# Three edits around a one-core two-block model: when the first weights are asked for, when the low-rank weights are asked for, and who does the last combination

**Profiler page.** One profiled execution on the slowest core, in us unless ns is written; L12 is line 12 of the kernel. 1 busy time (PEld: TensorE's weight loads), 2 busy tenths in 40 slices (PEclk: granted clock), 3 DMA queues, 4 the chain that ended last, 5 costly groups with the idle time before them and its releaser, 6 DMA issues. The chain is left out here.

```text
span 3451.5 us, 79808 instructions
## 1 busy us (share of the span) xinstructions
PE 2999.9 (87%) x34143; PEld 2293.8 (66%) x34143; DVE 1340.6 (39%) x2528; ACT 894.3 (26%) x1656; POOL 283.1 (8%) x361
## 2 busy tenths in 40 slices
PE   7998889999898799999987798965799898899875
PEld 5765567878773678787855577744367866677753
DVE  3244434332455443322173322211578544322222
ACT  3244422121335222212262210000443333101001
POOL 1013310000303000000000000000210430000000
PEclk9989999999999899999997999987799999999987
DMA  7423223323325243242212989998212214999996
GB/s 201 102 74 147 99 49 98 97 76 107 85 61 203 71 110 87 75 117 86 66 63 108 426 342 387 420 426 356 95 55 81 57 35 159 426 405 424 424 426 280
DMA packets 375788, 639.16 MB, mean 185 GB/s; under 512 B 90436, under 2 KB 327665, under 8 KB 339449
## 3 DMA queue, kind: packets, MB, share of 16 engines
q1 hardware_dynamic: 350025, 601.98, 47.9%
q10 hardware_dynamic: 21264, 23.88, 2.0%
q0 software_dynamic: 4256, 9.68, 0.8%
HBM read 611.06 MB, written 24.38 MB: 184 GB/s over the span
## 5 line engine op out<-in xcount | busy, mean ns | idle before, releaser
L1951 PE MATMUL moe_ps<-moe_ring,moe_scratch 128*32 128x128 f32 x12928 | 421.9, 287 | 138.5 <-DMA moe_ring<-in_moe_w_gu 88.7
L1951 PEld LDWEIGHTS moe_ps<-moe_ring,moe_scratch 128*32 128x32 f32 x12928 | 385.5, 116 | 183.3 <-issue 111.3
L212 PE MATMUL ffn_in_ps<-ffn_xhi,ffn_in_whi 128*128 128x512 f32 x704 | 280.3, 398 | 8.5 <-DVE ffn_xlo L408 8.5
L2142 DVE TENSOR_TENSOR moe_scratch<-moe_scratch,moe_ps 128x64 f32<-128x64 f32 x204 | 54.8, 268 | 593.3 <-ACT moe_scratch L2011 593.3
L213 PE MATMUL ffn_in_ps<-ffn_xlo,ffn_in_whi 128*128 128x512 f32 x704 | 280.0, 398 | 0.0
L214 PE MATMUL ffn_in_ps<-ffn_xhi,ffn_in_wlo 128*128 128x512 f32 x704 | 279.6, 397 | 0.0
L1935 PE MATMUL moe_ps<-xT,moe_hot 128*32 128x256 f32 x3296 | 226.8, 401 | 16.8 <-issue 16.8
L1961 PE MATMUL moe_ps<-moe_ring,moe_scratch 128*32 128x256 f32 x3232 | 211.0, 381 | 10.4 <-issue 10.0
L1935 PEld LDWEIGHTS moe_ps<-xT,moe_hot 128*32 128x32 f32 x3296 | 136.7, 115 | 67.6 <-issue 31.6
L2011 ACT ACTIVATE moe_scratch<-moe_ps 128x64 f32<-128x64 f32 x204 | 44.8, 223 | 510.5 <-PE moe_ps L1951 457.7
L1961 PEld LDWEIGHTS moe_ps<-moe_ring,moe_scratch 128*32 128x32 f32 x3232 | 131.0, 111 | 67.3 <-issue 17.8
(11 more groups left out here) (733 smaller groups left out, 5659.2 us busy)
## 6 DMA issues: line engine op xcount, KB each, us to landing
moe_ring<-in_moe_w_gu SPq DMA_DIRECT2D x128, 2048.0 KB, 23.9
moe_ring<-in_moe_w_down SPq DMA_DIRECT2D x64, 2048.0 KB, 24.2
ffn_came<-in_ffn_w_in SPq DMA_DIRECT2D x88, 512.0 KB, 5.0
na_modw<-in_ada_w SPq DMA_DIRECT2D x6, 4096.0 KB, 13.6
rga_modw<-in_ada_w SPq DMA_DIRECT2D x16, 1024.0 KB, 6.3
expert_rows<-moe_y ACTq DMA_DIRECT2D x408, 32.0 KB, 6.5
da_in_w<-in_attn_w_qkv SPq DMA_DIRECT2D x12, 1024.0 KB, 5.2
ro_w<-in_rw_w_rkv SPq DMA_DIRECT2D x24, 512.0 KB, 3.7
```

Source lines behind the costliest of these rows:

```text
L212: nc.tensor.matmul(ps[0:width, slot * tiles + o], high, xhi[:, k], start=(k == 0), stop=False)
L1951: last = nc.tensor.matmul(psGU[j * BLK:(j + 1) * BLK, a], xbT[:, k], cols[:, j], start=(k == 0), stop=(k == KD - 1))
L2142: V.tensor_tensor(h[:, a].rearrange("p (m i) -> p i m", m=2), gated[:, a].rearrange("p (i m) -> p i m", m=2), psGU[:, a, HD:P].rearrange(" ...
```

**Starting point.**

| | us |
|---|---|
| median of 3 runs | 3458.35 |
| lowest, highest | 3456.77, 3459.23 |
| the profiled execution's own time | 3453.25 |
| its span in the profile | 3451.5 |
| TensorE busy | 2999.9 (87%) |
| VectorE, ScalarE, GpSimd busy | 1340.6 (39%), 894.3 (26%), 283.1 (8%) |
| mean granted TensorE clock | 0.935 |

**Computes.**

```
mod = silu(c) @ ada_w[0] + ada_b[0]                       # start: shift and scale of the first norm
hh  = rms_norm(x, norm1_g[0]) * (1 + sc1) + sh1;  proj = hh @ nsa_w_in
...
x   = layer_norm(alpha * x + moe(x), ln2_g[0], ln2_b[0])   # top of the RWKV stage
a   = sigmoid(a0 + (xa @ a1) @ a2);  w = ... tanh(xw @ w1) @ w2
...
out = layer_norm(alpha * x + moe(x), ln2_g[1], ln2_b[1])   # the end of the kernel
```

**Patch.**

1. In `constants` SyncE asks for the first weights once the second of eight modulation loads has landed, not the fifth; seven blocks of them, not six, are split there, so one and not two is left for the next block of the program.
2. In `rwkv_operands` SyncE waits for the two gathers of the last chunk before it asks for the low-rank weights.
3. In `combine_and_store` ScalarE first copies the rows of xT into `done`, in the order of the features, and TensorE reads them from there. For the first three chunks VectorE stops after the reciprocal; ScalarE multiplies by it and GpSimd adds the bias. The fourth chunk is finished by VectorE in two halves as before.

```diff
-            sp.wait_ge(m_loaded[KD // 2], 16)
+            sp.wait_ge(m_loaded[1], 16)
             early.load(sp)
...
-        early = EarlyWeights(B, "nsa_in", x_scope, KD, 2 * P, loads, head=6)
+        early = EarlyWeights(B, "nsa_in", x_scope, KD, 2 * P, loads, head=7)
...
+            for c in range(TC - 1):                                   # GpSimd, behind the gathers
+                pool.wait_ge(scaled, c + 1)
+                nc.gpsimd.tensor_tensor(done[:, c], done[:, c], bias[:], ALU.add).then_inc(biased, 1)
...
             for c in range(TC - 1):                                   # SyncE
-                sp.wait_ge(finished, c + 1)
+                sp.wait_ge(biased, c + 1)
                 sp.dma_start(B.out[0, c * P:(c + 1) * P, :], done[:, c]).then_inc(stored, 16)
             for h in range(2):
-                sp.wait_ge(finished, TC + h)
+                sp.wait_ge(finished, h + 1)
...
             def scaled_rows(c):                                       # TensorE
-                rows = B.xT[:, :, c * P:(c + 1) * P].rearrange("p b (k i) -> p b i k", k=4)
+                pe.wait_ge(x_ordered, c + 1)
                 for h in range(2):
-                    nc.tensor.matmul(ps[:, c, h * SEQ:(h + 1) * SEQ].rearrange("p (b i k) -> p b i k", b=4, k=4), scaled_ident[:], rows[:, 4 * h:4 * h + 4],
-                                     start=True, stop=False)
+                    cols = slice(h * SEQ, (h + 1) * SEQ)
+                    nc.tensor.matmul(ps[:, c, cols], scaled_ident[:], done[:, c, cols], start=True, stop=False)
...
             for c in range(TC):                                       # ScalarE
+                nc.scalar.activation(done[:, c].rearrange("p (b i k) -> p b i k", b=KD, k=4), B.xT[:, :, c * P:(c + 1) * P].rearrange("p b (k i) -> p b i k", k=4),
+                                     ACT.Copy).then_inc(x_ordered, 1)
+            for c in range(TC):
                 act.wait_ge(centre_ready, c + 1)
...
+                if c < TC - 1:
+                    act.wait_ge(inverted, c + 1)
+                    act.wait_ge(gained, c + 1)
+                    nc.scalar.activation(done[:, c], done[:, c], ACT.Copy, scale=one(rstd, c)).then_inc(scaled, 1)
...
             def finish(c, parts):                                     # VectorE
                 dve.wait_ge(rooted, c + 1)
                 nc.vector.reciprocal(one(rstd, c), one(root, c)).then_inc(inverted, 1)
+                if c < TC - 1:
+                    return
...
                 if s == 2:                                            # SyncE, rwkv_operands
+                    for k in range(2):
+                        sp.wait_ge(got[k][LAST], 16)
                     for dst, name in ((a1, "rw_a1_2"), (w1, "rw_w1_2")):
```

More of the change, by code:

```diff
@@ L2170, in combine_and_store @@
         got = [[B.sem(f"{N}e_got{k}{c}") for c in range(TC)] for k in range(2)]
-        rows_loaded, ident_ready, diag_ready, weighed, summed, centre_ready, squared, rooted, inverted, gained, finished, stored = (
-            B.sem(N + "e_" + x) for x in ("rows_loaded", "ident_ready", "diag_ready", "weighed", "summed", "centre_ready", "squared", "rooted", "inverted", "gained", "finished", "stored"))
+        rows_loaded, ident_ready, diag_ready, weighed, summed, centre_ready, squared, rooted, inverted, gained, scaled, biased, x_ordered, finished, stored = (
+            B.sem(N + "e_" + x) for x in ("rows_loaded", "ident_ready", "diag_ready", "weighed", "summed", "centre_ready", "squared", "rooted", "inverted", "gained", "scaled", "biased", "x_ordered", "finished", "stored"))
         block = st.enter_context(nc.Block())
```

**After the run.** Run time stayed within half a per cent, down by 0.21%.

The changed kernel took 3449.07 us (median of 9 runs, 3446.17 to 3458.28), the kernel before 3458.35 us (median of 9, 3453.23 to 3463.74). The two medians lie 9.3 us apart. The ratio on record is 0.9979 with a 95% interval of 0.9969 to 0.9989: 7.3 us faster (0.0021 x 3458.35), somewhere between 3.8 and 10.7.

The account below looks back on a forecast made before the run. The prediction took three short serial chains, outside the expert and dense loops that fill the 3451.5 us span, to reach the end. Savings of 3.4, 1.6 and 1.5 us sum to 6.5, giving about 3452 us, range 3448 to 3456.5.

Parts of the forecast that it names:

- The last combination, forecast at 3.4 us: Last combination: ordering rows on ScalarE and sharing the last pass of three chunks should save 3.4 us.
- the pace of the first chunks: Last combination: TensorE's strided read, 3.65 us for four instructions against 1.90 contiguous, paces the first chunks at about 5.5 us each.
- the new pace of all chunks: Last combination: ScalarE, with a squaring and a scaling in each chunk, about 3.3 us with the root between, becomes the pace.
- The two closing half passes: End of the last combination: VectorE's two closing half passes should come at about 3442.6 us instead of 3446.36.
- what is given back behind them: End of the last combination: the third chunk's store, behind GpSimd, runs into the last ones, costing 0.4 us.
- The low-rank weights, forecast at 1.6 us: Normalising the rows: waits of 0.63 and 0.79 us for gathers sharing DMA engines, and some tenths later; 1.6 us saved.
- ScalarE's own work cap the gain: Normalising the rows: ScalarE's own work limits what asking later for the low-rank weights can win to 1.6 us.
- The start, forecast at 1.5 us: Program start: about 1 us from earlier first weights, plus some 0.5 us in the next block from seven early splits.
- interleaved, the last megabyte should land near 36.6: Program start: the last modulation megabyte, interleaved with the first weights, lands near 36.6 us; about 1 us saved.
- The seventh block split early: Program start: seven blocks instead of six split early should save some 0.5 us in the next block.
- The forecast way to slower: TensorE at half clock in the last combination, GpSimd holding stores, modulation weights late: 3460 us; slower had chance 0.04.

**Why the prediction was right or wrong.**

The forecast was 3452 us, 6.5 us saved; 7.3 (3.8 to 10.7) were measured. Two of its three terms came true in kind, one did not. Their errors (some 0.5 us too much for the end, 1.2 too little for the low-rank weights, 1.35 too much for the start) largely cancelled, so that the total fits is in part luck.

The main cause. The gain comes from two places. In the last combination TensorE no longer reads its residual rows strided: with that part alone the stage took 31.26 us instead of 33.90, and with everything 31.11. At the top of the RWKV stage the gathers no longer share the DMA engines with one megabyte of low-rank weights: with that part alone 28.06 us instead of 30.05, and 2.8 us in the mean of the profiled kernels with and without it. The low-rank weights were still in time for their first use. For the end, the four kernels with the old combination took 34.15 us in the mean (33.90, 34.23, 34.28, 34.17), so the change is worth 3.0 there. The first product comes 0.15 us sooner (mean of 45.09, 45.01 and 45.00 against 45.10, 45.18, 45.20 and 45.26). The sum, 6.0 us, lies inside the measured interval. The remaining 1.3 us is not told from chance.

The last combination, forecast at 3.4 us, measured 2.8 in the two profiles and 3.0 against the mean.
- TensorE's strided read was forecast as the pace of the first chunks: right, at 5.2 us a chunk and not 5.5, as the groups of instructions overlap (3432.81 - 3427.60). Four instructions took 1.88 us, not 3.65, and in the changed kernel VectorE's first joining passes, which add the second gathered row, stood 3.4 us apart, not 5.2. They still waited for TensorE, 0.57 and 0.64 us. ScalarE, forecast as the new pace of all chunks, held up only the last one, where VectorE stood idle for 0.81 us until the root. The Trainium skill, "SBUF — State Buffer", section "Door 1: The DMA port swizzle", says that SBUF has lines of 16 bytes and that each access that crosses to a new line pays a penalty. The old read took floats that lie 128 bytes apart, and the trace agrees, at about twice the time.
- The two closing half passes, with which VectorE finishes the last chunk, were forecast 3.8 us sooner and came 4.46 us sooner: 2.68 with the rows in order alone, and 1.78 more with the last passes handed over.
- The term that was mis-sized is what is given back behind them, forecast at 0.4 us. It was 1.67: from the start of the closing halves to the end of the span 6.81 us (3451.8 - 3444.99), against 5.14 before. One us of it is the halves themselves, 2.40 us instead of 1.41, and the other 0.7 the stores. GpSimd's addition for the third chunk runs from 3443.37 to 3446.17 us, and the first half, which started at 3444.99, took 1.74 us instead of 0.75. Without that addition the halves took 1.42 us and the stage 29.71.
- Handing the last passes of three chunks to ScalarE and GpSimd therefore brought nothing that can be told from chance: 0.15 us on top of the ordered rows, less than the 0.35 us by which the first joining pass differs between the two profiles, and a loss of 0.8 to 1.0 us by itself (34.94 us against 34.15 in the mean and 33.90 in the kernel before). The forecast had it as a source of the gain.

The low-rank weights, forecast at 1.6 us, measured 1.9 in the two profiles and 2.8 in the mean: right in kind, too small in size. The forecast read one execution, and that was a mild one. Its waits for gathers add up to 1.6 us; in another kernel with the same code there, 5.3 us of waits (0.51, 0.45, 1.88, 1.89 and 0.59 us) made the stretch 33.99 us long. The new order takes all of them away. The forecast had ScalarE's own work cap the gain at 1.6 us, and that was too low even for the two profiles: the first gathered row also came 0.25 us sooner (7.32 us after the first weight request, not 7.57).

The start, forecast at 1.5 us, measured 0.15: wrong. The failing step is "interleaved, the last megabyte should land near 36.6", which took an early request for an early transfer. Asked for at 16.7 us, the weights were split at 37.74 us as before, and the copy and the turn of the modulation row waited behind them on ScalarE and VectorE as before. What the runs showed in its place is an exchange of packet for packet. From 17 to 32 us, while ScalarE's queue carried the modulation weights, it moved 796 packets with 5.82 MB, and SyncE's queue moved 784 packets with only 0.22 MB: its packets are of some 280 bytes, where ScalarE's are of some 7 KB. From 32 to 34 us, with ScalarE's queue nearly dry, SyncE's queue moved 0.45 MB. The Trainium skill, "DMA: Bandwidth & Descriptors", section "Queues, rings and completion order", states that a queue's descriptors are consumed in order on each DMA engine, and that an engine turns from one queue to the next packet by packet. The trace agrees with it.

The vector rows ahead of the weights on SyncE's queue, the last of which TensorE gets at 27.49 us (27.32 before), can have played only the smaller part. From 28 to 32 us they were through, and the queue still moved only 0.06 MB. At one packet of 256 bytes for each of ScalarE's 796, I estimate that the weights would have moved about 0.2 of their 1.05 MB by 32 us even at the head of their queue. With the same early request on GpSimd's queue, where the packets are of some 3 KB, the split began at 33.93 us, but the last modulation load came at 38.28 instead of 34.23, and the first product stood at 44.81, 0.3 us sooner than before. No run kept the small packets and took the rows away, so that part rests on the packet counts. The DMA engines are busy throughout from 14 to 34 us (a share of 1.05, before and after), so an order of requests trades one load against the other.

The seventh block split early moved work inside the same chain. The two early splits grew from 1.48 and 1.76 us to 1.70 and 2.03, and the modulation row was ready 0.46 us later (41.41 against 40.95). The two late splits shrank from 0.63 and 0.69 us to 0.42 and 0.43, and the first product stood at 45.09 us, where it was at 45.10.

The forecast way to slower, TensorE at half clock in the last combination, did not come: there its four instructions took 1.88 us, in the changed kernel and with the ordered rows alone.

**What to carry to other kernels.**

Asking for a load sooner helps only where the bytes can move sooner: look at how busy the DMA engines are, at how large its packets are beside those of the other queues, and at what its own queue holds ahead of it. Prefer to ask later for what is needed late, since that frees both. Before a pass is handed to GpSimd, list VectorE's passes with both operands in SBUF that will run beside it; here the one just before the end cost 1.4 us (31.11 against 29.71 without it). A change worth 0.2% is measured in its own stretch, and one execution of the kernel before can flatter or hide a wait.

**What the runs showed of the hardware that was not expected.**

- GpSimd and VectorE nearly exclude each other. In the changed kernel VectorE's gain pass started at 3442.03 us beside an addition of GpSimd that ended at 3442.89, and it lasted to 3443.98: 1.95 us, of which 1.09 lie behind the addition, where it takes 1.28 alone. So all but some 0.2 us of it stood still. A joining pass, which has one operand in PSUM, took 1.28 us beside the first addition (3437.73 us, inside 3437.11 to 3439.47). And GpSimd's third addition, begun while VectorE's slow pass ran, took 2.80 us instead of 2.36. The Trainium skill, "SBUF — State Buffer", section "Who interferes with whom", states that a VectorE instruction with two SBUF inputs contends with a GpSimd instruction that reads SBUF, that the port pair they share is an exclusive lock, and that the order of issue decides who blocks. The traces agree, but for those 0.2 us.
- Two queues that both have work share the DMA engines by packets and not by bytes: 796 packets with 5.82 MB against 784 with 0.22 MB from 17 to 32 us of the changed kernel, and 124 packets with 0.90 MB against 117 with 0.39 MB from 28 to 32 us with the weights on GpSimd's queue.
- Closing stores that follow close behind a store of 512 KB end later: from the first closing request to the end of the span 5.05 us in the changed kernel (the third chunk's request ends at 3446.54) and 4.99 with the last passes shared and the rows not put in order, against 4.36 before and 4.40 both with the rows in order alone (3449.2 - 3444.80) and in the changed kernel without GpSimd's third addition (3449.7 - 3445.30).
- Stretches that no edit touches drift by as much as the change is worth or more. From the first product of the first projection to the first request of the RWKV stage it took 2367.1 us before, 2367.5 in the changed kernel and 2361.9 to 2373.8 in the others. From the first product of the RWKV projection to the first request of the last combination it took 975.3 us before, 980.0 in the changed kernel, 977.4 to 979.6 in five other kernels, and 988.9 in the one with the weights on GpSimd's queue.
